# The last stage of a PEER layer: second operand of the row dots and sums moved to two PSUM banks, one bank each for half turns and dots, first loads in another order

**Trace summary.** How to read it: one execution, slowest core, us unless ns; L and a number is a source line. 1 busy time by engine, 2 the same in 40 slices (tenths; PEclk the granted TensorE clock), 3 DMA queues, 4 the chain that set the end, 5 groups by cost and what they waited for, 6 DMA issues and landing times.

```text
span 4542.2 us, 41705 instructions
## 1 busy us (share of the span) xinstructions
PE 4006.0 (88%) x12950; PEld 2156.9 (47%) x12950; DVE 3055.5 (67%) x6581; ACT 1062.1 (23%) x2380; POOL 1864.3 (41%) x1524
## 2 busy tenths in 40 slices
PE   5999989799999888899767988988889998899993
PEld 1444438566655545565543434444444443444441
DVE  0111137633337976795776888998899888988798
ACT  0111113244411355676541100110101110011110
POOL 0000000100010033123136777677767777777784
PEclk8999999589999999999888999999999999999997
DMA  8111135422254387567569999999999999999996
GB/s 309 57 50 52 43 136 153 129 79 73 83 188 150 103 300 276 179 216 295 194 240 346 372 347 336 357 377 336 342 341 377 367 336 344 347 376 391 374 379 247
DMA packets 558252, 1134.97 MB, mean 250 GB/s; under 512 B 44364, under 2 KB 305996, under 8 KB 552928
## 3 DMA queue, kind: packets, MB, share of 16 engines
q0 software_dynamic: 187312, 680.61, 39.7%
q1 hardware_dynamic: 355768, 408.99, 26.9%
q10 hardware_dynamic: 14976, 43.00, 2.4%
HBM read 1048.12 MB, written 84.33 MB: 249 GB/s over the span
## 4 chain that ended last, share of the span: by engine, by line
PE 23%; DVE 23%; POOL 11%; DMA 10%; issue 9%; ACT 1%; SPq 1%; DVEq 0%; ACTq 0%; POOLq 0%
POOL late L1786 10%; DVE tl_acc L2340 7%; DMA late<-in_peer_u,ids 6%; PE tl_ps L1885 5%; DVE late L2333 5%; PE tl_ps L1955 4%; PE tl_ps L2060 2%; PE tl_ps L2046 2%; PE tl_ps L1903 2%; PE tl_ps L1928 2%; PE tl_ps L2006 2%; DMA late<-in_peer_v,ids 1%; POOL big L1798 1%; DMA big<-in_peer_u 1%; PE tl_ps L1859 1%
## 5 line engine op out<-in xcount | busy, mean ns | idle before, releaser
L1786 POOL DMA_INDIRECT late<-in_peer_u,ids x640 | 851.1, 1330 | 862.4 <-DVE late L2333 646.3
L2060 PE MATMUL tl_ps<-big 128*128 128x512 f32 x2048 | 942.6, 615 | 153.6 <-POOL big L1798 150.5
L1786 POOL DMA_INDIRECT late<-in_peer_v,ids x640 | 761.4, 1190 | 415.9 <-DVE tl_acc L2340 245.7
L2340 DVE SCALAR_TENSOR_TENSOR tl_acc<-late,big,tl_acc 128x1024 f32<-128x1024 f32 x640 | 862.8, 1348 | 96.2 <-DMA late<-in_peer_v,ids 42.7
L2333 DVE SCALAR_TENSOR_TENSOR late<-late,tl_h2g 128x1024 f32<-128x1024 f32 x640 | 812.1, 1304 | 159.7 <-DMA late<-in_peer_u,ids 156.1
L2046 PE MATMUL tl_ps<-big 128*128 128x512 f32 x2048 | 905.1, 595 | 0.0
L2060 PEld LDWEIGHTS tl_ps<-big 128*128 128x128 f32 x2048 | 402.5, 198 | 677.3 <-issue 506.0
L2046 PEld LDWEIGHTS tl_ps<-big 128*128 128x128 f32 x2048 | 381.8, 191 | 432.0 <-issue 432.0
L1885 PE MATMUL tl_ps<-big 128*128 128x384 f32 x1152 | 398.5, 497 | 7.0 <-ACT tl_route_or_g L2121 4.7
L2239 ACT COPY big<-tl_ps 128x512 f32<-128x512 f32 x256 | 138.1, 589 | 1047.1 <-PE tl_ps L2033 1047.0
L387 PE MATMUL pj_ps_z<-big,late 128*128 128x512 f32 (+1 forms) x864 | 351.4, 566 | 9.8 <-DMA big<-in_w_in 9.1
(11 more groups left out here) (316 smaller groups left out, 4039.1 us busy)
## 6 DMA issues: line engine op xcount, KB each, us to landing
big<-in_peer_u SPq DMA_DIRECT2D x128, 512.0 KB, 7.2
big<-in_peer_v SPq DMA_DIRECT2D x128, 512.0 KB, 9.1
big<-in_w_merge SPq DMA_DIRECT2D x72, 512.0 KB, 4.0
s_g<-late ACTq DMA_DIRECT2D x32, 1024.0 KB, 6.2
tl_route_or_g<-s_g SPq DMA_DIRECT2D x32, 1024.0 KB, 22.7
big<-in_w_peer_q SPq DMA_DIRECT2D x48, 512.0 KB, 4.8
big<-in_w_branch SPq DMA_DIRECT2D x72, 256.0 KB, 4.4
late<-in_w_ada SPq DMA_DIRECT2D x8, 2048.0 KB, 7.8
```

The costliest lines, as they stand in the source:

```text
L1786: nc.gpsimd.indirect_dma_start(ring[:, n % R, :], None, table[0], bass.IndirectOffsetOnAxis(ap=keep.ids[:, at:at + 1], axis=0)).then_inc(r ...
L2060: mm = nc.tensor.matmul(ps_o[v % 2][:, b, :], w[:, slot, i * P:(i + 1) * P], vch[:, slot, b * 512:(b + 1) * 512], start=(c == 0), stop=(c ...
L2340: nc.vector.scalar_tensor_tensor(out=acc[:], in0=ring[:, n % R, :], scalar=wts[:, k:k + 1], in1=acc[:], op0=ALU.mult, op1=ALU.add).then_in ...
```

**Starting point.**

| | us |
|---|---|
| median of 3 runs | 4546.19 (4544.03 to 4553.81) |
| profiled execution, whole time | 4543.83 |
| span of its instructions | 4542.2 |
| PE busy / DVE busy / POOL busy / ACT busy in the span | 4006.0 / 3055.5 / 1864.3 / 1062.1 |
| last stage (2340 us to the end of the span) | 2202 |

**Task.**

```python
v1, i1 = lax.top_k(s[:, :, 0], PEER_TOPK)
v2, i2 = lax.top_k(s[:, :, 1], PEER_TOPK)
cand = (v1[..., :, None] + v2[..., None, :]).reshape(T, PEER_HEADS, PEER_TOPK * PEER_TOPK)
vs, ic = lax.top_k(cand, PEER_TOPK)
...
act = jax.nn.gelu(jnp.einsum('tkd,td->tk', u_tab[ii], xi, preferred_element_type=jnp.float32))
return jnp.einsum('tk,tkd->td', (gi * act).astype(x.dtype), v_tab[ii])
```

**Change tried.** Of the row instructions from the second gathered tile on (rows 256 to 1279, four tiles), the second tensor operand moves from SBUF to two PSUM banks, `ps_row`: for the dots half a copy of `h2g` is put there first, and for the sums half the running sum itself lies there, read and written in place. The first gathered tile stays as it was. To free the banks, `values` now uses banks 2 and 3 and banks 6 and 7 in turn, all transposes use bank 4 and all dense dots bank 5.

```diff
-        ps_o = [ps[:, 2 * b:2 * b + 2, :] for b in range(2)]
-        ps_t = [ps[:, 4 + b, :] for b in range(2)]
-        ps_a = [ps[:, 6 + b, :] for b in range(2)]
+        ps_row = ps[:, 0:2, :].rearrange("p b n -> p (b n)")
+        ps_o = [ps[:, b:b + 2, :] for b in (2, 6)]
+        ps_t, ps_a = ps[:, 4, :], ps[:, 5, :]
...
                 if k == 0:
                     dve.wait_ge(h2g_in, 16 * gi + 16)
+                if k == 0 and gi == 1:
+                    dve.wait_ge(sc_done, TILES * PH)
+                if k == 0 and gi >= 1:
+                    s_.link(nc.vector.tensor_copy(ps_row, h2g[:]))
                 dve.wait_ge(row_in[n % R], 16 * (n // R) + 16)
-                nc.vector.scalar_tensor_tensor(out=ring[:, n % R, :], in0=ring[:, n % R, :], scalar=1.0, in1=h2g[:], op0=ALU.mult, op1=ALU.mult,
+                nc.vector.scalar_tensor_tensor(out=ring[:, n % R, :], in0=ring[:, n % R, :], scalar=1.0, in1=ps_row if gi else h2g[:], op0=ALU.mult, op1=ALU.mult,
                                                accum_out=dots[:, k:k + 1]).then_inc(used, 1)
...
             def add_row(n):
                 k = n % ROWS - PICKS
+                into = ps_row if n >= ROWS else acc[:]
                 dve.wait_ge(row_in[n % R], 16 * (n // R) + 16)
                 dve.wait_ge(used, n)
-                nc.vector.scalar_tensor_tensor(out=acc[:], in0=ring[:, n % R, :], scalar=wts[:, k:k + 1],
-                                               in1=acc[:], op0=ALU.mult, op1=ALU.add).then_inc(used, 1)
+                nc.vector.scalar_tensor_tensor(out=into, in0=ring[:, n % R, :], scalar=wts[:, k:k + 1],
+                                               in1=into, op0=ALU.mult, op1=ALU.add).then_inc(used, 1)
...
-                s_.link(nc.vector.memset(acc[:], 0.0))
+                s_.link(nc.vector.memset(ps_row if gi else acc[:], 0.0))
...
-            def finish(f, total, x2):
-                s_.link(nc.vector.tensor_tensor(total, total, gate2, ALU.mult))
+            def finish(f, made, total, x2):
+                s_.link(nc.vector.tensor_tensor(total, made, gate2, ALU.mult))
```

The first four `add_dense` become copies, and the clearing of the four sums before them goes:

```diff
-                    dve.wait_ge(gm_done, NBATCH)
-                    s_.link(nc.vector.memset(dacc.rearrange("p i n -> p (i n)"), 0.0))
...
-                if v >= GC:
+                if v < GC:
+                    nc.vector.tensor_copy(dacc[:, i, :], made).then_inc(add_done, 1)
+                else:
                     dve.wait_ge(add_done, v - GC + 1)
-                nc.vector.tensor_tensor(dacc[:, i, :], dacc[:, i, :], ps_o[v % 2].rearrange("p b n -> p (b n)"), ALU.add).then_inc(add_done, 1)
+                    nc.vector.tensor_tensor(dacc[:, i, :], dacc[:, i, :], made, ALU.add).then_inc(add_done, 1)
```

On PE the two halves of the turn of the next step now stand on both sides of the dense dots, and each waits for ACT's copy of the half before it; ACT's copies are split alike around the gelu:

```diff
             for s in range(NCH):
                 if s + 1 < NCH:
-                    turn_u(s + 1)
+                    turn_u(s + 1, 0)
                 dots_of(s)
+                if s + 1 < NCH:
+                    turn_u(s + 1, 1)
                 if s >= GC:
                     values(s - GC)
```

More of the change, by code:

```diff
@@ L1686, in _ @@
                         sp.dma_start(ut_in[:, s, :], T["peer_u"][0, s * P:(s + 1) * P, :]).then_inc(u_in[s], 16)
-            def load_u(s):
-                sp.wait_ge(t_done, 2 * (s - 2) + 2)
-                sp.dma_start(ut_in[:, s % 2, :], T["peer_u"][0, s * P:(s + 1) * P, :]).then_inc(u_in[s % 2], 16)
-            def load_v(s):
-                g = s // GC
-                if g >= 2:
-                    sp.wait_ge(pv_done, GC * (g - 1))
-                sp.dma_start(vch[:, s % (2 * GC), :], T["peer_v"][0, s * P:(s + 1) * P, :]).then_inc(v_in[s % (2 * GC)], 16)
-            def load_g(o, b):
-                if o >= 2:
-                    sp.wait_ge(w_done, OCT * (o - 1))
-                part = slice(16 * b, 16 * b + 16)
-                sp.dma_start(gp[:, o % 2, part].rearrange("p b c t -> p b (c t)"),
-                             T["g"][part, :, OCT * o * BLK:OCT * (o + 1) * BLK].rearrange("b p n -> p b n")).then_inc(gp_in[o % 2], 16)
+                if kind == "query" and g == NG - 1 and j == 8:
+                    sp.wait_ge(h_out, 2 * TILES)
+                    for b in range(GT):
+                        sp.wait_ge(st_x1[b], 16 * NG)
+                    for b in range(2):
+                        sp.wait_ge(st_h2[b], 16 * ((TILES + 1 - b) // 2))
+                    for b in range(2):
+                        sp.wait_ge(g_stored[b], 16 * (BLK // 2))
+                    load_g(0, 0)
+            load_u(2)
+            load_v(0)
+            load_v(1)
             for k in range(2):
                 sp.wait_ge(st_sc[k], 16 * TILES * PH // 2)
-            for b in range(GT):
-                sp.wait_ge(st_x1[b], 16 * NG)
-            for b in range(2):
-                sp.wait_ge(st_h2[b], 16 * ((TILES + 1 - b) // 2))
             for b in range(2):
@@ L2026, in _, with turn_u @@
                         query_unit(s, g, j)
-            def turned(q, n, src):
-                if q >= 2:
-                    pe.wait_ge(t_out, q - 1)
-                for a in range(n):
-                    tr = nc.tensor.transpose(ps_t[q % 2][:, a * P:(a + 1) * P], src(a), ident[:])
+            def turn_u(s, b):
+                if b == 0:
+                    pe.wait_ge(u_in[s % 2], 16 * (s // 2) + 16)
+                if s > 0 or b > 0:
+                    pe.wait_ge(t_out, 2 * s + b)
+                for a in range(4):
+                    tr = nc.tensor.transpose(ps_t[:, a * P:(a + 1) * P], ut_in[:, s % 2, (4 * b + a) * P:(4 * b + a + 1) * P], ident[:])
                 tr.then_inc(t_done, 1)
-            def turn_u(s):
-                pe.wait_ge(u_in[s % 2], 16 * (s // 2) + 16)
-                for b in range(2):
-                    turned(2 * s + b, 4, lambda a: ut_in[:, s % 2, (4 * b + a) * P:(4 * b + a + 1) * P])
             def dots_of(s):
                 pe.wait_ge(t_out, 2 * s + 2)
-                if s >= 2:
-                    pe.wait_ge(geld_done, s - 1)
+                if s >= 1:
+                    pe.wait_ge(geld_done, s)
                 for k in range(DC):
-                    mm = nc.tensor.matmul(ps_a[s % 2], utt[:, s % 2, k, :], h2t[:, k, :], start=(k == 0), stop=(k == DC - 1))
+                    mm = nc.tensor.matmul(ps_a, utt[:, s % 2, k, :], h2t[:, k, :], start=(k == 0), stop=(k == DC - 1))
                 mm.then_inc(act_done, 1)
@@ L2234, in _, with out_u @@
             gate_rows(NBATCH - 1)
-            def out(q, dst, n):
-                act.wait_ge(t_done, q + 1)
-                src = ps_t[q % 2][:, 0:n * P].rearrange("p (k e) -> p k e", k=n)
-                nc.scalar.copy(dst, src).then_inc(t_out, 1)
-            def out_u(s):
-                if s == 0:
+            def out_u(s, b):
+                if s == 0 and b == 0:
                     act.wait_ge(h2_done, TILES)
-                if s >= 2:
+                if s >= 2 and b == 0:
                     act.wait_ge(act_done, s - 1)
-                for b in range(2):
-                    out(2 * s + b, utt[:, s % 2, 4 * b:4 * b + 4, :], 4)
+                act.wait_ge(t_done, 2 * s + b + 1)
+                nc.scalar.copy(utt[:, s % 2, 4 * b:4 * b + 4, :], ps_t.rearrange("p (k e) -> p k e", k=4)).then_inc(t_out, 1)
             gelu_at = {step_of(ROWS * gi + PICKS): gi for gi in range(1, len(GATHER))}
@@ L2259, in _ @@
                     act.wait_ge(pv_done, GC * (s // GC - 1))
-                nc.scalar.activation(w[:, s % (2 * GC), :], ps_a[s % 2], ACT.Gelu_apprx_tanh).then_inc(geld_done, 1)
+                nc.scalar.activation(w[:, s % (2 * GC), :], ps_a, ACT.Gelu_apprx_tanh).then_inc(geld_done, 1)
+                if s + 1 < NCH:
+                    out_u(s + 1, 1)
                 if s in gelu_at:
@@ L2506, in _ @@
                         dve.wait_ge(gate2_in, 16)
-                    finish(gi, acc[:], x1g)
+                    finish(gi, ps_row if gi else acc[:], acc[:], x1g)
                 while s < NCH and step_rows[s] <= n:
```

43 lines of the change are left out of this document (29 added, 14 removed).

**Predicted.** The prediction took the speed of the rows, what each costs DVE and POOL, as the bound. Halves -99, start -16 and copies +5 made -110 us against 4543.8, so 4434 us, range 4395 to 4480.

**After the run.** Run time went down by 2.6%.

| | before | after |
|---|---|---|
| median of four runs each, us | 4545.55 (4544.03 to 4553.81) | 4426.2 (4423.84 to 4430.62) |
| ratio, 95% interval | | 0.9735 [0.9718, 0.9752] |
| profiled execution, us | 4543.83 | 4423.84 |

The change takes 119 us off by the medians, 2.65% by the ratio; the forecast was 110 off, 4434 us. Measured again in another series, the change gave 0.9701 [0.9684, 0.9718]: the same kernel, 0.0034 or 15 us apart. So differences between ratios of one series are sharper than differences between series.

What follows compares the result with a forecast made beforehand.

Steps and rivals of the forecast that it cites:

- dots halves: Dots halves: -20 us each in tiles 5 to 7, -6 in tile 8; four copies of `h2g` add 5.
- sums halves: Sums halves of the gathered tiles: -8 us each in tiles 5 to 7 and -9 in tile 8.
- start, loads and banks: Start: earlier u loads let PE give `values` sooner in the first sums, -16 us, between 0 and -33.
- A product behaves as `add_dense` does: Row products with a PSUM operand: dots fall from 1325 to 1220 ns, sums from 1356 to 1284, 91 us of DVE time.
- the 60 ns: Extra accumulator-read time of the only row product with a PSUM output, 142 instead of 81 to 83 ns; kept as a rival.
- its rival of 4526: PSUM operands cost 60 ns per row instruction and again on sums' writes, 92 us, giving 4526 us; chance 6%.
- Of DVE's 32 us of waits for rows in a dots half, 7 go: Dots halves of tiles 5 to 7: freer POOL removes 7 of DVE's 32 us waiting for u rows.
- The floors of 220 us: Dots halves: PE's steps and the transfers at 392 GB/s each need 220 us a half.
- Early load of gates at nothing, single banks at nothing: Early gates and single banks cost nothing; 6.87 us of matmuls cover ACT's copies, except in four first steps without `values`.
- The slow rival: Single banks put ACT between PE's matmuls, PE loses 227 us, the kernel takes 4610 us; chance 4%.
- Transfers taking it back: Nearly full DMA engines leave dots halves unchanged; only sums halves and start gain, 4506 us; chance 14%.
- PE as the bound: PE becomes the bound and everything else lines up, dots and sums halves at 220 us, total 4362 us; chance 12%.

**Why the prediction was right, and where not.**

The time (4434 forecast, 4426 measured) and the mechanism held; two terms were off in opposite directions (dots halves too small by 17, sums halves too large by 13), and that the sum came so near is in part luck. By its steps, with the differences of the ratios taken times 4545.55 us:

| term | forecast | measured |
|---|---|---|
| dots halves, four copies included | -66 + 5 = -61 | -78 (0.9790 against 0.9961) |
| sums halves | -33 | -20 (0.9916 against 0.9961) |
| start, loads and banks | -16 | -18 (0.9961) |
| sum of the terms | -110 | -116 |
| whole change | -110 | -120 (0.9735) |

- *A product behaves as `add_dense` does.* Right: 1217 and 1287 ns against the 1220 and 1284 taken. The accumulator read stays at 82 ns, so the 60 ns of the earlier trace rows do not come with an operand in PSUM; the sums, which also write PSUM but have no accumulator to read, do not pay them either. The rule of the Trainium skill that was set against it ("VectorE: DVE Perf Modes", section on the TRN2 errata) would have led to 4500 us or so; the trace shows neither its price nor that time. (The prediction lets the same table lead once to 4500 us and once to its rival of 4526; its working gives the first.)
- *Of DVE's 32 us of waits for rows in a dots half, 7 go.* Too few. For all tiles the wait went from 129.5 to 44.0, 21 us a half, since most of it was POOL's slow gathers after all. Not all of it was kept, since DVE now waits for PE's `values`, in tile 8 above all, as the forecast had it there (-6; the window gained 10.6). The floors of 220 us that I put against it held: from the copy of `h2g` to the last read the dots halves of tiles 5 to 7 take 231.2, 225.7 and 228.3 us. The upper end of the forecast's range does not follow from the reason given for it: with none of the 7 the sum would be 4455, not 4480.
- *Sums halves at -8 each, tile 8 at -9.* The first was near: from first to last row -11, -6.5 and -7.5 us in the profiles. The second failed: from the last dot to the last sum tile 8 went from 210.5 to 214.2 us, though its rows alone went from 204.6 to 199.8. Between its halves DVE needs ACT's gelu of the dots (L2266), which stands at one fixed place in ACT's order, behind the gelu and copy of a certain dense step. The dots were finished earlier against PE's steps, so PE had not yet come to that step and ACT, and with it DVE, waited for it. Single instructions of ACT and DVE there, with the idle time before them, and then the same instruction of DVE before:

```profile
4167.86 0.58 ACT L2247 COPY big<-tl_ps 128x512 f32<-128x512 f32 x1
...
4171.06 1.47 DVE L1376 TENSOR_TENSOR big<-ex,tl_tot 128x128 f32<-128x128 f32 x1
...
4182.47 0.58 ACT L2247 COPY big<-tl_ps 128x512 f32<-128x512 f32 x1
...
4182.93 0.32 ACT L2266 ACTIVATE big<-big 128x128 f32<-128x128 f32 x1
...
4183.36 0.29 DVE L2361 TENSOR_TENSOR big<-big 128x128 f32<-128x128 f32 x1 [10.82 <-ACT big L2266]
```

```profile
4298.50 0.29 DVE L2353 TENSOR_TENSOR big<-big 128x128 f32<-128x128 f32 x1 [2.04 <-ACT big L2263]
```

  The wait was 2.04 us before and is 10.82 now, so 8.8 us went back here, and 6.0 more in five waits for `values` in that half. This is read from the trace; a kernel with that gelu at another place was not tried.
- *Start at -16.* Right in size (12 to 24), and for the reason given: the loads bring PE's first `values` 13.5 us earlier. The sign that I announced for it, DVE's wait for PE in the first sums gone, was wrong: 18.8 us remain in the first four `add_dense`, as PE still waits 39.2 us for u there.
- *Early load of gates at nothing, single banks at nothing.* PE's first turn comes at 2348.4 us, against 2349.1 without the early load, so it cost nothing that the profiles show. PE waits 3.3 us for ACT's copies, in the first four steps, where the forecast said the cover is missing. The slow rival is out.
- *Rivals.* Transfers taking it back fell with the dots halves, which got shorter, and with the runs with fewer gates. PE as the bound was the nearest other case: PE's share of the time in the dots half of tile 5 went from 0.91 to 0.95, and its granted clock from 0.95 to 0.98, as that rival had it; but its 4362 us needed every wait to go.

**What to carry to other kernels.**

Where the mean of a vector instruction lies well above its median, look at what GpSimd does beside its long ones; a second operand moved from SBUF to PSUM freed both engines here, and the freed gathers were worth about as much as the shorter products (some 43 of 98 us). A wait "for DMA" on gathered rows can be a wait for the engine that issues the gathers: cut the bytes and see whether the wait moves. After such a gain look for the wait that has appeared in its place (here DVE's for PE) before tuning further, and test whether it is slack: moving it here cost nothing and won nothing.
